# Another order of the mixer's steps in the in-order queues, with the convolution's result and one scratch tile in other buffers

**Profiler page.** The page is one execution under the profiler, slowest core; times in us unless marked ns, Lnnn a source line. Parts: engine busy times, 40 slices in busy tenths (PEclk is TensorE's granted clock), DMA queues, the critical chain, the costliest instruction groups (busy, mean ns, idle before and its releaser), DMA issues.

```text
span 3557.9 us, 32174 instructions
## 1 busy us (share of the span) xinstructions
PE 2908.2 (82%) x10440; PEld 1848.2 (52%) x10440; DVE 2654.8 (75%) x5533; ACT 975.9 (27%) x1955; POOL 1215.4 (34%) x1039
## 2 busy tenths in 40 slices
PE   8859897798978989699796988789886998866666
PEld 7647555464545646366463655457453664632222
DVE  2266877977788876988679787896769887697665
ACT  1112332224312242222322243123431234212111
POOL 0012433333433333333433344333433233334442
PEclk9779999898989999899897999889998999988888
DMA  3228999999999999999999999999999998989997
GB/s 145 118 75 360 384 420 384 364 394 371 392 367 378 376 352 375 353 389 371 421 400 359 383 396 407 370 385 358 365 399 360 383 362 323 403 322 391 422 421 319
DMA packets 181317, 1273.40 MB, mean 358 GB/s; under 512 B 21152, under 2 KB 21408, under 8 KB 30624
## 3 DMA queue, kind: packets, MB, share of 16 engines
q0 software_dynamic: 147456, 1073.81, 75.7%
q1 hardware_dynamic: 31392, 189.16, 13.1%
q10 hardware_dynamic: 2304, 8.39, 0.6%
HBM read 1262.89 MB, written 8.39 MB: 357 GB/s over the span
## 4 chain that ended last, share of the span: by engine, by line
PE 55%; DVE 23%; issue 8%; DMA 8%; ACT 5%; POOL 0%; ACTq 0%; DVEq 0%; POOLq 0%
PE acc L1192 23%; PE pD L968 9%; DMA ring<-in_peer,idx 7%; DVE ring L685 7%; PE pA L1134 6%; PE pA L1157 5%; PE pC L968 3%; DVE XB L660 2%; ACT L705 1%; DVE ar L433 1%; DVE ar L552 1%; PE pD L975 1%; PE pA L1086 1%; PE pC L1115 1%; DVE ar L633 1%
## 5 line engine op out<-in xcount | busy, mean ns | idle before, releaser
L391 POOL DMA_INDIRECT ring<-in_peer,idx x1024 | 1213.0, 1185 | 2308.5 <-PE acc L1192 1919.3
L1192 PE MATMUL acc<-ring,diag 128*128 128x512 f32 x2680 | 1396.1, 670 | 441.4 <-ACT diag L928 416.4
L685 DVE CUSTOM_DVE_ANT_0 ring<-ring,H 128x1024 f32<-128x1024 f32 x1024 | 1233.5, 1223 | 237.5 <-DMA ring<-in_peer,idx 228.4
L1192 PEld LDWEIGHTS acc<-ring,diag 128*128 128x128 f32 x2680 | 560.3, 216 | 1118.1 <-issue 595.9
L660 DVE SCALAR_TENSOR_TENSOR XB<-ring,wgt,XB 128x1024 f32<-128x1024 f32 x354 | 454.9, 1285 | 19.7 <-DVE XB L660 0.5
L917 ACT ACTIVATE gel<-dots 128x4 f32<-128x4 f32 x256 | 52.5, 205 | 1139.6 <-DVE dots L685 1138.9
L705 ACT ACT_TABLE_LOAD x261 | 334.9, 1283 | 7.9 <-POOL maskn L379 3.2
L968 PE MATMUL pD<-hTx,wst 128*128 128x256 f32 x1344 | 317.5, 393 | 17.8 <-issue 12.5
L928 ACT ACTIVATE diag<-ident,wgt 128x128 f32<-128x128 f32 x670 | 222.8, 392 | 385.7 <-DVE wgt L650 385.2
L968 PEld LDWEIGHTS pD<-hTx,wst 128*128 128x128 f32 x1344 | 262.0, 197 | 73.9 <-issue 33.0
L1157 PE MATMUL pA<-hTx,wst 128*128 128x256 f32 x896 | 206.1, 387 | 8.9 <-ACT hTx L873 8.9
(11 more groups left out here) (186 smaller groups left out, 2719.7 us busy)
## 6 DMA issues: line engine op xcount, KB each, us to landing
wst<-in_w_all SPq DMA_DIRECT2D x133, 1024.0 KB, 9.4
ring<-in_w_all SPq DMA_DIRECT2D x19, 1024.0 KB, 15.0
ring<-in_peer,idx POOLq DMA_INDIRECT x1024, 10.3
H<-in_norm SPq DMA_DIRECT2D x16, 512.0 KB, 14.0
ar<-in_x SPq DMA_DIRECT2D x8, 512.0 KB, 6.3
XB<-in_x SPq DMA_DIRECT2D x8, 512.0 KB, 8.0
stream<-XB ACTq DMA_DIRECT2D x8, 512.0 KB, 9.5
ar<-stream SPq DMA_DIRECT2D x8, 512.0 KB, 8.8
```

The costliest lines, as they stand in the source:

```text
L391: pool.indirect_dma_start(ring[:, s % RING, :], None, peer[:, :], bass.IndirectOffsetOnAxis(idx[:, n % 4, k:k + 1], 0)).then_inc(s_land[s ...
L685: dve.tensor_tensor_reduce(u, u, H[:, n % 3, :], 1.0, 0.0, ALU.mult, ALU.add, dots[:, k:k + 1]).then_inc(s_dot, 1)
L1192: mm = pe.matmul(acc[:, j * 512:(j + 1) * 512], diag[:, r % RD, :], ring[:, s % RING, D + j * 512:D + (j + 1) * 512], start=(k == 0), stop ...
```

**Starting point.**

- median of three executions: 3559.68 us (3556.1 to 3562.45)
- the profiled execution: time, span: 3559.68 us, 3557.9 us
- granted TensorE clock, mean: 0.904
- busy: TensorE, VectorE, ScalarE, GpSimd: 2908.2, 2654.8, 975.9, 1215.4 us
- moved by DMA: 1273.40 MB, mean 358 GB/s
- of it gathered rows (queue q0): 1073.81 MB
- idle of GpSimd ahead of a gather, for a slot that TensorE frees: 1919.3 us
- idle of GpSimd for the first indices: 251.9 us

**Reference program.**

```python
def hybrid_mixer(h, ...):                    # per layer, s = 1024 tokens, d = 1024
    q, k, v, z, xbc, dt_raw, sc_b, sc_c, sc_v = split(h @ w_in)
    y_sb = stick_breaking_attention(q, k, v)                     # 4 heads of 64
    xbc = silu(causal_depthwise_conv(xbc, ssm_conv_w) + ssm_conv_b)
    y_ssm = rmsnorm((ssd_scan(xs, dt, A, B, C) + D * xs) * silu(z), ssm_norm_w)
    y_sc = sc_b * causal_depthwise_conv(sc_c * sc_v, sc_conv_w)
    return concat(y_sb, y_ssm, y_sc) @ w_out

def peer_ffn(h, w_q, sub_keys, u, v):
    q = (h @ w_q).reshape(b, s, 4, 2, 128)
    s_top, i_top = top_k(einsum(q, sub_keys), 16)
    best, pos = top_k(s_top[..., 0, :, None] + s_top[..., 1, None, :], 16)
    expert = take(i_top[0] * 128 + i_top[1], pos)                # 4 x 16 of 16384 a token
    gate = softmax(best)
    act = gelu(einsum('btd,bthkd->bthk', h, u[expert]))
    return einsum('bthk,bthkd->btd', gate * act, v[expert])

for i in range(2):                                               # two layers
    x = x + hybrid_mixer(rmsnorm(x, norm1_w[i]), ...)
    x = x + peer_ffn(rmsnorm(x, norm2_w[i]), ...)
return rmsnorm(x, final_norm_w)
```

**Modification.** The places of nearly all pieces of the mixer move. The load of x moves from -0.14 to -0.01, the norm from -0.065 to 0.0, the start of E1 from -0.015 to 0.035, and all later stages by about 0.05 to 0.085 of a period; the steps within them lie nearer together in places (WO 0.018 for 0.022 a chunk) and a little wider in others (E2, heads). The convolution's result moves from two rows of `ar` into the XB slots of the group itself, so VectorE waits, for items from 4 on, until the item that had the slot is stored. The choice of experts of a group's first block has its scratch in `AR[4]` instead of `AR[3]`; `AR[4]` is also where x is loaded, and that load now waits for the first block's indices (`s_idx`) instead of the end of the first top-16 (`s_st1`). ScalarE's own wait for those indices goes, and its norm of the second block now waits for VectorE's evictions of the first (`s_hTr`). The arithmetic is the same. The diff, cut to its core (the hunks left out move places of the same kind):

```diff
--- before.py
+++ after.py
@@ -99,8 +99,8 @@
...
     spans = [0.5 + w / 1024 for _, _, w in head_widths(g)]
-    unit = 0.21 / sum(spans)
-    out, at = [], 0.355
+    unit = 0.22 / sum(spans)
+    out, at = [], 0.425
     for span in spans:
...
@@ -108,17 +108,18 @@
...
 def ssm_times(g):
-    return [(0.166 + 0.097 * i, 0.087) for i in range(len(GROUPS[g]))]
-
-
-F_X, F_N = -0.14, -0.065
-F_E1, D_E1 = -0.015, 0.0265
-F_E2, D_E2 = 0.17, 0.038
-F_WO, D_WO = 0.575, 0.022
-F_N2 = 0.67
-F_H2T = 0.70
-F_WQ, D_WQ = 0.718, 0.024
-F_ST2, D_BLK = 0.823, 0.112
+    unit = 0.19 / len(GROUPS[g])
+    return [(0.225 + i * unit, unit) for i in range(len(GROUPS[g]))]
+
+
+F_X, F_N = -0.01, 0.0
+F_E1, D_E1 = 0.035, 0.0265
+F_E2, D_E2 = 0.23, 0.04
+F_WO, D_WO = 0.66, 0.018
+F_N2 = 0.738
+F_H2T = 0.772
+F_WQ, D_WQ = 0.79, 0.024
+F_ST2, D_BLK = 0.895, 0.115
 
...
@@ -183,7 +184,9 @@
...
             T = P * len(GROUPS[g])
-            return ar[:, 0:2, :].rearrange("p a c -> p (a c)")[:, 0:6 * T].rearrange("p (c t) -> p c t", c=6)
+            lo = GROUPS[g][0] % 4
+            slots = XB[:, lo:lo + len(GROUPS[g]), :].rearrange("p a c -> p (a c)")
+            return slots[:, 0:6 * T].rearrange("p (c t) -> p c t", c=6)
 
...
@@ -306,7 +309,7 @@
...
                 if g > 0:
-                    sp.wait_ge(s_st1, g)
+                    sp.wait_ge(s_idx, GROUPS[g - 1][0] + 1)
                 for i, n in enumerate(GROUPS[g]):
...
@@ -409,7 +412,7 @@
...
                     for r in range(2):
-                        yield base + F_N + 0.016 * i + 0.030 + 0.004 * r
+                        yield base + F_N + 0.012 * i + 0.008 + 0.003 * r
                         dve.wait_ge(s_hTp, 2 * n + r + 1)
...
@@ -424,6 +427,9 @@
...
                 xbcT = conv_out(g)
+                for n in seqs:
+                    if n >= 4:
+                        dve.wait_ge(s_stored[n % 4], 16 * (n // 4))
                 for i in range(6):
...
@@ -533,11 +539,11 @@
...
                     then(tt(y, y, tmp, ALU.add))
-                    yield at + 0.85 * u
+                    yield at + 0.78 * u
                     dve.wait_ge(s_ydg, 2 * n + 2)
...
                     tt(y, y, gates(g)[:, i, :], ALU.mult).then_inc(s_ys, 1)
-                    yield at + 1.06 * u
+                    yield at + 0.98 * u
                     dve.wait_ge(s_ynT, n + 1)
...
@@ -573,18 +579,18 @@
...
                 for c in range(4):
-                    yield base + F_WQ + D_WQ * c + 0.035
+                    yield base + F_WQ + D_WQ * c + 0.027
                     dve.wait_ge(s_sc, 4 * g + c + 1)
...
                     wk = [(AR[4], AR[0])[i][:, j * P:(j + 1) * P] for i, j in halves]
-                    yield from top16(base + F_WQ + D_WQ * c + 0.035, D_WQ / 4, src, wk,
+                    yield from top16(base + F_WQ + D_WQ * c + 0.027, D_WQ / 4, src, wk,
                                      [t8[:, i, j, :] for i, j in halves], [ti[:, i, j, :] for i, j in halves])
...
                     at = base + F_ST2 + D_BLK * i
-                    cand, work = (AR[2], AR[1])[i], (AR[3], AR[0])[i]
+                    cand, work = (AR[2], AR[1])[i], (AR[4], AR[0])[i]
                     yield at
...
@@ -725,12 +731,12 @@
...
                     xs = AR[4 + i]
-                    yield base + F_N + 0.016 * i
+                    yield base + F_N + 0.012 * i
                     tables(LOG)
...
                         chunk_used(act, ("w3", g - 1))
-                    if n > 0 and i == 0:
+                    if n > 0:
                         act.wait_ge(s_hTr, 2 * n)
...
@@ -746,8 +752,6 @@
...
                     act.wait_ge(s_pj, 12 * g + c + 1)
-                    if c == 0 and g > 0:
-                        act.wait_ge(s_idx, GROUPS[g - 1][0] + 1)
                     evict("x", pre[:, 2 * c:2 * c + 2, 3:3 + T], two((pD, pC)[c % 2]))
...
@@ -950,7 +954,7 @@
...
                     for r in range(2):
-                        yield base + F_N + 0.016 * i + 0.022 + 0.004 * r
+                        yield base + F_N + 0.012 * i + 0.006 + 0.003 * r
                         pe.wait_ge(s_xn, n + 1)
...
@@ -1158,7 +1162,7 @@
...
                     mm.then_inc(s_q2, 1)
-                    yield base + F_WQ + D_WQ * c + 0.025
+                    yield base + F_WQ + D_WQ * c + 0.018
                     pe.wait_ge(s_q2T, 4 * g + c + 1)
...
```

More of the change, by code:

```diff
@@ L327, in norm2_rows @@
             def norm2_rows(g):
-                yield g - 1 + 0.60
+                yield g - 1 + 0.62
                 sp.wait_ge(s_ys, last(g) + 1)
@@ L436, in early @@
                 dve.tensor_copy(hist[:, :, :], pre[:, :, T:T + 3]).then_inc(s_cpre, 1)
-                yield base + F_E1 + D_E1 * 5.6
+                yield base + F_E1 + D_E1 * 5.3
                 dve.wait_ge(s_evA, 10 * g + 6)
@@ L442, in early @@
                 tt(d8(0), d8(0), bias, ALU.add).then_inc(s_sp, 1)
-                yield base + F_E1 + D_E1 * 6.4
+                yield base + F_E1 + D_E1 * 6.3
                 dve.wait_ge(s_a, 2 * g + 1)
@@ L447, in early @@
                     op1=ALU.mult).then_inc(s_a, 1)
-                yield base + F_E1 + D_E1 * 6.7
+                yield base + F_E1 + D_E1 * 7.0
                 dve.wait_ge(s_evA, 10 * g + 7)
@@ L514, in mix @@
                     ins.then_inc(s_G, 1)
-                    yield at + 0.72 * u
+                    yield at + 0.65 * u
                     y = y_ssm
@@ L548, in mix @@
                     hb = NH_SB * n + h
-                    yield base + f + 0.65 * d
+                    yield base + f + 0.45 * d
                     tb, sb_ = AR[h % 2], AR[2 + h % 2]
@@ L559, in mix @@
                 for c in range(4):
-                    yield base + F_WO + D_WO * c + 0.024
+                    yield base + F_WO + D_WO * c + 0.014
                     dve.wait_ge(s_o, 4 * g + c + 1)
@@ L779, in early @@
                 evict("sc", prod[:, :, 2:2 + T], pv)
-                yield base + F_E1 + D_E1 * 6.1
+                yield base + F_E1 + D_E1 * 5.95
                 tables(LOG)
@@ L815, in mix @@
                     act.activation(AR[2], AR[2], ACT.Exp).then_inc(s_L, 1)
-                    yield at + 0.91 * u
+                    yield at + 0.84 * u
                     tables(LOG)
@@ L826, in heads @@
                         hb = NH_SB * n + h
-                        yield base + f + 0.25 * d
+                        yield base + f + 0.15 * d
                         tables(SIG)
@@ L842, in copies @@
                         hb = NH_SB * n + h
-                        yield base + f + 1.25 * d
+                        yield base + f + 1.0 * d
                         act.wait_ge(s_wTp, hb + 1)
@@ L851, in copies @@
                             i = seqs.index(n)
-                            yield base + f + 1.65 * d
+                            yield base + f + 1.35 * d
                             act.wait_ge(s_pv, hb + 1)
@@ L875, in mix @@
                 for c in range(4):
-                    yield base + F_WQ + D_WQ * c + 0.020
+                    yield base + F_WQ + D_WQ * c + 0.014
                     act.wait_ge(s_q2, 4 * g + c + 1)
@@ L880, in mix @@
                                    ACT.Copy).then_inc(s_q2T, 1)
-                    yield base + F_WQ + D_WQ * c + 0.031
+                    yield base + F_WQ + D_WQ * c + 0.023
                     act.wait_ge(s_kp, 4 * g + c + 1)
@@ L1067, in mix @@
                     mm.then_inc(s_ydg, 1)
-                    yield at + 1.0 * u
+                    yield at + 0.95 * u
                     pe.wait_ge(s_yn, n + 1)
@@ L1095, in turns @@
                         hb = NH_SB * n + h
-                        yield base + f + 1.05 * d
+                        yield base + f + 0.85 * d
                         pe.wait_ge(s_w, hb + 1)
@@ L1105, in turns @@
                         mm.then_inc(s_wTp, 1)
-                        yield base + f + 1.4 * d
+                        yield base + f + 1.15 * d
                         c, lo, b = h // 2, HD * (h % 2), blk(n)
@@ L1130, in mix @@
                         if i:
-                            yield base + F_WO + D_WO * c + 0.010
+                            yield base + F_WO + D_WO * c + 0.007
                         for k in range(KT):
@@ L1151, in mix @@
                     for f in range(2):
-                        yield base + F_WQ + D_WQ * c + 0.010 * f
+                        yield base + F_WQ + D_WQ * c + 0.008 * f
                         if c >= 2 and f == 0:
```

**Outcome.** The edit cost 3.4% of the run time.

The changed kernel takes 3682.32 us (3672.66 to 3688.22), the kernel before 3561.06 us beside it: a ratio of 1.0337, 95% interval 1.031 to 1.0365, 121 us slower. The engines do the same work: VectorE is busy 2655.0 us against 2654.8. What grew is idle time, and ScalarE's table loads, 291 for 261.

The account below looks back on a forecast made before the run. VectorE was taken to set the pace around a group boundary, busy 25.37 of 26 us. Costs of 80 us less 49 us of gains gave 3560 + 80 - 49 = 3591 us; predicted 3590 us, range 3520 to 3675.

Parts of the forecast that it names:

- 49 us of gains: Whole kernel: 12 us from the prologue, at most 7 us from the last period, 30 us from projections starting relatively sooner.
- 70 us for the late x: Seven group boundaries: late x and second block's norm stall VectorE, all three engines stop, 10 us each, +70 us.
- The forecast chain: Group boundary: 8.8 us for x, 4.2 us on ScalarE, 1 us of transposes, 14 us; VectorE stands 8 to 9 us.
- The second block's norm: Group boundary: now behind the first eviction, only 1.5 rows ahead of its own, adding an estimated 1 to 2 us.
- The better balance, 30 us back: Each period: projections start relatively sooner beside VectorE's index work, TensorE busy only 11 of 26 us; 4 us a period.
- 12 us from the prologue and 7 us from the last period: Second block's index work leaves the prologue, 12 us; mixer work moves into the transfer-bound last period, at most 7 us.
- 10 us for the waits on stored blocks: Layer 1: the new waits on stored blocks add 10 us.
- The prediction's way to the other side: Boundaries: 11-row ring fills, VectorE catches up, stalls cost half (-35 us), balance gives twice (-30 us): 3526 us; faster 0.32.

**Why the prediction had the direction and missed the size.**

The prediction said 3590 us (3520 to 3675), slower with a chance of 0.62. The time is 3682 us: slower it is, by four times what was forecast, and just outside the range. The main cause of the outcome is that the next blocks' x, its norm and the weights queued behind it come only with the first expert indices: with the load and the norm alone put back in their old places the kernel took 3626 us, 52 us of the 121 (as a ratio to the kernel before beside it, like all shares here). With the indices of a group's first block early as well it took 3606 us, another 17 us, and with the old spacing inside the state-space part 3570 us, another 42 us; some 9 us are left. In points of the time before that is 1.46 + 0.48 + 1.17 + 0.26 = 3.37, the whole of the loss, each share with an uncertainty of 0.3 to 0.4 points and the rest with 0.14. The shares hang a little on the order: on top of early indices, x and norm are worth 46 us.

The steps of the prediction that failed are three terms. It put the late indices' effect on the gather at nothing (17 to 28 us), it put the spacing of steps inside the state-space part at nothing (42 us), and it counted 49 us of gains that did not come. Its largest term, 70 us for the late x, was near the measured 52, but through a chain that the trace does not show; that is luck in part.

- **The late x costs time around each boundary: right, but not by the path that was forecast.** It was put at 10 us for each of seven places; measured are 52 us, 7.4 us for each. (The seventh is the start of the first period; behind the last boundary no group follows.) The forecast chain was 8.8 us for the x, 4.2 us of ScalarE and 1 us of transposes, with VectorE standing in front of the transposes. The x took 3.6 us, as the gathers that would have shared the transfers stood still: with the gathers running on early indices, the same load took 8.2 us. ScalarE was as forecast: 1577.29 to 1581.47 us is 4.2 us, the table load in it 1.28 us, and the next activation begins 0.01 us behind it. The Trainium skill (ScalarE: Activation LUTs, What ACT_TABLE_LOAD costs) gives the load 1283 ns, with which the trace agrees, and a drain of about 1380 ns on top, which this place of the trace does not show. VectorE took the first block's transposes without a wait. It had stood 8.3 us for something else: the x and the weights behind it are requested at the same instant as the first gather, and that row comes into use 10.9 us after its request and not 6.2. With x back, VectorE stood 3.0 us there. The second block's norm was forecast at 1 to 2 us and stopped VectorE for 3.05 us.
- **What the index wait does to the gather: missed entirely.** The prediction read the move of the first block's indices from 0.911 to 0.983 of the period only for what SyncE does with them. GpSimd needs them as well. It runs some 16 us ahead of VectorE, about 5 rows; the indices used to come 11 rows ahead of the boundary, 15 us before GpSimd asked for them, and now come 2 rows ahead. So it stands 11.5 us at each of seven boundaries, and VectorE runs out of rows. With only this added to the kernel before, it took 3587 us, 28 us more; taken out of the changed kernel it gave back 23 us, and 17 us once x was in its old place. Well over half of the 80 us of waiting thus cost no time.
- **The better balance, 30 us back: it did not appear.** It was an estimate of 4 us a period, because TensorE was busy only 11 of 26 us beside VectorE's index work. That window lies well ahead of the boundary; at the boundary itself TensorE was busy 24.59 of 26 us already. In the 48 rows from 32 ahead of a boundary to 16 behind it TensorE is idle a mean of 36.9 us in the kernel before, 45.6 us in the changed one, and 39.7 us in the 3570 us run, which has the new places of all other stages.
- **The spacing inside the state-space part: put at nothing, it took 42 us.** The prediction looked at where whole stages stand, and passed over the follow-up steps within them. VectorE's step for the state products stood 0.013 of a period (1.7 rows) behind their place on TensorE and now stands 1.0 row behind it, the one for the transposes 0.7 row and now 0.4. VectorE stands there 47.6 and 62.9 us instead of 16.6 and 17.7. With the old spacing put back the waits fell to 22.8 and 28.0 us, and the time by 42 us.
- **12 us from the prologue and 7 us from the last period: neither came.** Both were estimates without a measured row behind them. The first dot product is 2.8 us later than before and not 12 us sooner, as its time is set by the first indices, and those came 7.8 us later (GpSimd waits 259.8 us for them, not 251.9). The last period takes 343.7 us against 342.9.
- **10 us for the waits on stored blocks: the waits are as long as that.** VectorE waits for the stores to `out` twice, 11.3 us in all, both in layer 1, and the 9 us of rest are near it; what they cost in time no run shows by itself.

The miss of 90 us adds up: 49 us of gains that did not appear, 42 us for the spacing, 17 us for the indices, less the 18 us by which the late x was put too high. The prediction's way to the other side, a ring full enough to hide half of the stalls, holds for the standing gather alone, and not for the kernel.

**What to carry to other kernels.**

In a kernel whose order is laid down by places in in-order queues, list for each moved result everyone who waits for it, prefetchers above all, and compare its lead with theirs: an engine that runs 5 rows ahead needs its indices more than 5 rows ahead. Look twice at a semaphore that releases an urgent transfer and, at the same instant, others that could have gone earlier. And price the distance from a producer's step to its follow-up as carefully as the place of whole stages: here the spacing within one stage was worth 42 us, with the same number of instructions.

**What was not expected of the hardware.**

The same 512 KB load of x landed in a median of 8.8 us beside running gathers and in 3.6 us when they stood still. A gathered row came into use 6.2 us after its request with nothing else requested beside it, 10.9 us when 1 MB of x and two weight chunks were requested within 0.9 us of it. TensorE's granted clock in the window with the stall was a mean of 0.72 of full speed, with 10.13 us of work in 26 us; at the same boundary of the kernel before it was 0.93, with 24.59 us of work.
